# Statistics, normalising and value stores of the input projections, in another order

**Profile.** One profiled execution on the slowest core, in us unless ns is written; L12 is line 12 of the kernel. 1 busy time (PEld: TensorE's weight loads), 2 busy tenths in 40 slices (PEclk: granted clock), 3 DMA queues, 4 the chain that ended last, 5 costly groups with the idle time before them and its releaser, 6 DMA issues.

```text
span 2399.5 us, 33673 instructions; the slowest of 8 cores (2375.1 to 2399.5 us)
## 1 busy us (share of the span) xinstructions
PE 2152.5 (90%) x11952; PEld 990.8 (41%) x11952; DVE 1220.9 (51%) x1201; ACT 1213.6 (51%) x1701; POOL 522.9 (22%) x590
## 2 busy tenths in 40 slices
PE   4989887978999999999997998789889999999995
PEld 1433443443434444444443444444433444444442
DVE  3443454454338870787054536443435497339823
ACT  1313786655565631666223177785456555245531
POOL 1100111110103440344010111111200245215520
PEclk9988998999999999999998988889999999999998
DMA  9656222553424454456466552144622445535633
GB/s 210 128 94 154 66 59 69 143 89 48 62 37 72 74 86 67 84 105 119 71 124 141 114 136 71 28 156 69 102 35 45 66 71 90 76 54 110 120 55 100
DMA packets 152386, 215.95 MB, mean 90 GB/s; under 512 B 60576, under 2 KB 83360, under 8 KB 152224
## 3 DMA queue, kind: packets, MB, share of 16 engines
q0 software_dynamic: 72448, 122.79, 34.7%
q1 hardware_dynamic: 79776, 91.00, 12.3%
HBM read 296.19 MB, written 23.07 MB: 133 GB/s over the span
## 4 chain that ended last, share of the span: by engine, by line
PE 60%; ACT 10%; SPq 9%; DVE 8%; issue 7%; DMA 5%; POOL 1%; DVEq 0%; ACTq 0%; POOLq 0%
PE psum L335 30%; PE psum L1264 13%; SPq L595 5%; PE psum L324 3%; SPq L1033 2%; PE psum L705 2%; PE psum L667 2%; PE psum L673 2%; PE psum L207 2%; DVE HB L286 1%; PE psum L739 1%; PE psum L219 1%; DVE XA L307 1%; PE psum L692 1%; ACT PP L776 1%
## 5 line engine op out<-in xcount | busy, mean ns | idle before, releaser
L335 PE MATMUL psum<-HB,WS 128*128 128x512 bf16 x1664 | 367.6, 381 | 9.8 <-DVE GT L1321 5.2
L335 PE MATMUL psum<-HA,WS 128*128 128x512 bf16 x1664 | 366.8, 380 | 8.1 <-DMA WS<-w_mq 2.8
L1264 PE MATMUL psum<-G,WD 128*128 128x512 bf16 x1408 | 308.5, 379 | 0.0
L374 ACT ACTIVATE SQY<-psum 128x1024 bf16<-128x1024 f32 x96 | 98.3, 1023 | 368.5 <-PE psum L1264 250.4
L1364 POOL TENSOR_TENSOR G<-GT,UU 128x1024 bf16<-128x1024 f32 x88 | 217.0, 2465 | 199.5 <-ACT GT L1296 126.5
L335 PEld LDWEIGHTS psum<-HB,WS 128*128 128x128 bf16 x1664 | 162.2, 98 | 210.4 <-issue 19.2
L335 PEld LDWEIGHTS psum<-HA,WS 128*128 128x128 bf16 x1664 | 162.2, 98 | 205.7 <-issue 13.5
L1317 DVE SCALAR_TENSOR_TENSOR GT<-psum,PAR,GT 128x1023 f32<-128x1023 f32 x88 | 112.5, 1278 | 243.3 <-ACT GT L1286 242.9
L1264 PEld LDWEIGHTS psum<-G,WD 128*128 128x128 bf16 x1408 | 137.8, 98 | 166.1
L539 DVE TENSOR_TENSOR RT<-psum,CSN 128x512 f32<-128x512 f32 x128 | 81.1, 683 | 176.2 <-PE psum L324 176.1
L324 PE MATMUL psum<-HA,WS 128*128 128x512 bf16 x512 | 126.4, 404 | 23.3 <-ACT RS L231 12.2
(11 more groups left out here) (154 smaller groups left out, 3122.6 us busy)
## 6 DMA issues: line engine op xcount, KB each, us to landing
WS<-w_up POOLq DMA_DIRECT2D x176, 256.0 KB, 4.0
WD<-w_dn POOLq DMA_DIRECT2D x64, 352.0 KB, 4.3
VR<-vd SPq DMA_DIRECT2D x24, 768.0 KB, 5.5
WS<-w_in POOLq DMA_DIRECT2D x64, 256.0 KB, 5.5
XA<-xT SPq DMA_DIRECT2D x16, 512.0 KB, 10.2
XB<-xT SPq DMA_DIRECT2D x16, 512.0 KB, 14.6
WS<-w_out POOLq DMA_DIRECT2D x32, 256.0 KB, 3.9
WS<-w_mkv POOLq DMA_DIRECT2D x32, 256.0 KB, 5.0
```

What stands on the lines that cost most here:

```text
L335: mm = pe.matmul(ps[b + tq], WS[:, s, kc, :], rhs(kc, tq), start=kc == 0, stop=kc == 7)
L374: act.activation(out=SQY[:, slot, :], in_=pair(bk.bank(tile)), func=AF.Square).then_inc(*bk.hit("sq", ("sq", nm, oc)))
L1264: mm = pe.matmul(ps[b + tq], WD[:, n % 3, i, :], G[:, gc, tbs(tq)], start=gc == 0, stop=gc == NGC - 1)
```

**Old kernel.**

| what | us |
|---|---|
| device time, median of 3 (2401.21 to 2404.03) | 2401.5 |
| span of the profiled execution, slowest core (core 4) | 2399.5 |
| spans of the 8 cores | 2375.1 to 2399.5 |
| busy: PE / DVE / ACT / POOL | 2152.5 / 1220.9 / 1213.6 / 522.9 |
| first matmul on HB, first layer / second layer | 129.23 / 1299.76 |
| first matmul of the mixing, first layer / second layer | 213.32 / 1386.67 |

**Reference program.**

```python
def rms_norm(x, g):
    y = x * lax.rsqrt(jnp.mean(jnp.square(x), -1, keepdims=True) + EPS)
    return y * g
for l in range(DEPTH):
    h = rms_norm(x, g_mix_pre[l])
    a_val, a_gate, b_x, b_gate, q, k, v = jnp.split(h @ w_in[l], IN_SPLITS, axis=-1)
    y_a = conformer_conv_mixer(a_val, a_gate, ...)      # starts with u = a_val * sigmoid(a_gate)
    y_b = griffin_recurrent_mixer(b_x, b_gate, ...)
    y_c = dilated_attention_mixer(q, k, v, cos, sin)    # rotates q and k first
    y = jnp.concatenate([y_a, y_b, y_c], axis=-1) @ w_out[l]
    x = x + rms_norm(y, g_mix_post[l])
    ...                                                 # cross-attention, gated ConvFFN
```

**Patch.** The second half's statistics take two chunks a step on ScalarE and TensorE, with a shorter delay. In the second layer VectorE does two chunks of the residual update (`dve_post`) ahead of the rotations and then two after each rotation. The second half's normalising (`dve_pre`) is woven in from the sixth rotation on, three chunks after each, instead of behind the gated products. The value stores are issued by ScalarE's queue, each right after a step of side work, instead of SyncE's.

```diff
--- before.py
+++ after.py
@@ -312,6 +312,16 @@
         for _ in side:
             pass
 
+    def some(side, n):
+        for _ in range(n):
+            next(side, None)
+
+    def by(side, n):
+
+        for i, _ in enumerate(side):
+            if i % n == n - 1:
+                yield
+
 
 
     def pe_proj(pe, tile, w, rhs, events, used=False):
@@ -393,7 +403,7 @@
         if l == 0 and h == 0:
             run(pe_stat_x(pe, (l, "mix_pre", 0)))
         if h == 0:
-            weave.add(pe_stat_x(pe, (l, "mix_pre", 1)), 4)
+            weave.add(by(pe_stat_x(pe, (l, "mix_pre", 1)), 2), 2)
         for i, (g, tq) in enumerate(GROUPS):
             if tq == 0:
                 pe_tiles(pe, l, h, (("b_x", g, 4 + g), ("b_gate", g, 6 + g)))
@@ -432,7 +442,7 @@
         if l == 0 and h == 0:
             run(act_pre(act, (l, "mix_pre", 0)))
         if h == 0:
-            weave.add(act_pre(act, (l, "mix_pre", 1)), 2)
+            weave.add(by(act_pre(act, (l, "mix_pre", 1)), 2), 1)
         for i in range(8):
             if i % 4 == 0:
                 act_b(act, l, h, i // 4)
@@ -444,6 +454,10 @@
                      in_=ps[bk.bank(tile)].rearrange("p (a c d) -> p a c d", a=4, c=2)).then_inc(
                 *bk.hit("vs", ("v_staged", l, blk), ("emptied", tile)))
             weave.tick()
+            for w in bk.due("act", ("v_staged", l, blk)):
+                act.wait_ge(*w)
+            act.dma_start(out=dr["vd"][:, 128 * blk:128 * blk + 128, :].rearrange("a t c -> t a c"), in_=VS[:, blk % 2, :, :]).then_inc(
+                *bk.hit("vd%d" % (blk % 2), ("v_out", l, blk), by=16))
         for ch in range(2):
             for tq in range(2):
                 tb = 2 * h + tq
@@ -485,9 +499,13 @@
             dve_first(dve)
             run(dve_pre(dve, (l, "mix_pre", 0)))
         elif h == 0:
-            weave.add(dve_post(dve, (l - 1, "ffn_post", 1), yf))
+            post = dve_post(dve, (l - 1, "ffn_post", 1), yf)
+            some(post, 2)
+            weave.add(by(post, 2))
         for i, (g, tq) in enumerate(GROUPS):
             for qk in range(2):
+                if h == 0 and (i, qk) == (2, 1):
+                    weave.add(by(dve_pre(dve, (l, "mix_pre", 1)), 3))
                 dve_rope(dve, l, h, g, tq, qk)
                 weave.tick()
         weave.finish()
@@ -506,8 +524,6 @@
                     dve.wait_ge(*w)
                 dve.tensor_tensor(out=UPB[:, ch, 32 + tb * TB:32 + (tb + 1) * TB], in0=ps[bk.bank(tile)], in1=SGT[:, tq, :],
                                   op=ALU.mult).then_inc(*bk.hit("glu", ("glu", l, ch, tb), ("emptied", tile)))
-        if h == 0:
-            run(dve_pre(dve, (l, "mix_pre", 1)))
 
     def dve_taps(dve, l):
 
@@ -597,10 +613,6 @@
                 blk = 8 * h + 2 * i + qk
                 if l and h == 0:
                     sp_store_x(sp, l, 1, blk)
-                for w in bk.due("sp", ("v_staged", l, blk)):
-                    sp.wait_ge(*w)
-                sp.dma_start(out=dr["vd"][:, 128 * blk:128 * blk + 128, :].rearrange("a t c -> t a c"), in_=VS[:, blk % 2, :, :]).then_inc(
-                    *bk.hit("vd%d" % (blk % 2), ("v_out", l, blk), by=16))
 
     def sp_store_x(sp, l, h, c):
         for w in bk.due("sp", ("x", (l - 1, "ffn_post", h), c)):
```

**Predicted.** It took TensorE's waits in both projection stages, from work order and SyncE's queue, as the bound: 12.0 + 11.6 + 7.2 - 3 = about 28 us, giving 2374 us, between 2362 and 2388; chance of faster 0.92.

**Effect.** Change in run time: -1.5%.

| what | before | after |
|---|---|---|
| device time, median (us) | 2401.5 | 2367.7 |
| span of the profiled execution, slowest core (us) | 2399.5 | 2365.5 |
| TensorE busy in that execution (us) | 2152.5 | 2136.4 |

The ratio of the times is 0.985, with a 95% interval of 0.984 to 0.987: some 34 us less. A later measurement of the same two kernels gave 2362.5 us and a ratio of 0.982 (0.978 to 0.986), some 42 us less. Times and ratios leave out the runs in which one half of the chip was clearly slowed by a lower granted clock.

A forecast was written before the change was run, and what follows sets the result against it.

The forecast's parts named there:

- HB and the root: Projection stages: TensorE's waits for the second half's normalised input and the root's bank go, 12.0 us first layer, 11.6 us second.
- The root's lateness: Projection stages: statistics run one chunk per step; with two, the root comes about three value blocks earlier.
- The values and the keys: Second layer's projection: waits for late-staged values (3.8 us) and last rotated keys (3.4 us), 7.2 us, should mostly go.
- The taps start some 15 us sooner: SyncE's queue: taps start with HB and the first products, some 15 us sooner; eight 0.52 us value stores leave each half.
- The price of a later last rotation, 3 us: VectorE ends the last rotation up to 8 us later, delaying the first product whose bank TensorE needs; 3 us taken off.
- The mixing should only shift: The mixing behind the projection stage was to shift only; no gain was counted for it.

**Why the prediction was right, and where its terms were off.**

The cause of the measured gain is that two limits of the same stage, the input projections, were lifted together. One is the order of work: the second half's statistics end in a root (RS), the root is needed by the normalised input (HB), and TensorE waited for both. The other is SyncE's in-order queue, where the value stores stood behind taps and moves. With only the value stores moved to ScalarE's queue the kernel took about 2379 us, with the new order alone 2382.7 us, with both 2362.5 to 2367.7 us, against 2401.5 to 2404 before. By stages the stores alone give 24.2 us, the order alone 20.1, both 39.7: they overlap by some 5 us.

- **HB and the root.** The prediction took off the waits for the normalised input and for the root's bank, 12.0 and 11.6 us. Right: both are gone in both layers, and the first half is 9.8 and 7.9 us shorter (9.8 and 6.7 with the stores left on SyncE's queue). Its 12.0 and 11.6 us are those of one core; the medians over the eight are 11.6 and 11.0 us. With the early statistics kept and the normalising put back behind the products, the HB waits were back (6.9 and 9.6 us) and the kernel took 2374 and 2382 us, as with the stores alone. So the place of the normalising is what takes away the HB waits. The early statistics allow it: in the second layer the root came 78.2 us into the stage before, 16 us after the last rotation, and 59.1 us into it after. The woven normalising without them was not run.
- **The root's lateness.** The prediction put it to the statistics running one chunk per step. That is part of it: the root also stood behind a sigmoid that waited for the first gated product and so for the moved rotations. With only the stores moved the wait stayed, at 3.3 and 5.9 us.
- **The values and the keys.** It counted 3.8 us of waits for values and 3.4 us for the last rotated keys, in the second layer only, and took them off since the queue would be shorter and start sooner. The waits went, and the values' part by the stores alone: ScalarE had waited 47 and 55 us a layer for buffers whose stores stood behind 48 taps and the moves, and no longer does. With the order alone these waits of ScalarE stayed (49 and 52 us), and so did TensorE's for values (4.1 and 5.3 us). Moving the stores frees the buffers and shortens the queue at once; no run takes the two apart. The first layer has the wait for values as well (medians 3.9 and 3.7 us over the cores), and the wait for keys was peculiar to the one core that was read: 3.39 us there, 0.0 to 0.4 us on the other seven. By luck the two errors nearly cancel.
- **"The taps start some 15 us sooner."** Too much. Counted from the first matmul of the second layer's stage (core 4 before, core 0 after) they start 90.0 us in (1196.31 to 1286.33) where they started 97.4 us in (1210.68 to 1308.12): 7.4 us. They no longer wait for HB but for the pads and the products. The queue ends 13 us sooner, since the eight stores left it as well.
- **The price of a later last rotation, 3 us.** The mis-sized term. The prediction held that up to six normalising operations would delay VectorE's last rotation by up to 8 us, and through the moves of SyncE's queue the first gated product, for whose bank TensorE waits. The path was right. But the last rotation ended 75.1 us into the second layer's stage instead of 62.5, 12.6 us later and not 8, because VectorE first stood 5.85 us for the root and only then did its six operations. The wait for the first product is 3.4 and 3.7 us, 7.1 in all, and slower matmuls follow it. With one normalising operation per rotation the wait fell to 0.2 and 1.0 us and the kernel took 2358.8 us.
- **Not counted: new waits.** In the second layer TensorE waits 3.5 us for rotations, where 1.8 us of waits for squares went; in the first it stands 2.2 us ahead of the mixing.
- **"The mixing should only shift."** It became 2.6 and 2.3 us shorter. TensorE's waits for loaded values in it fell from 4.5 us to none in the first layer, but only from 2.3 to 1.9 us in the second. Before, SyncE's queue waited 3.5 us for its own last value store to land before it could load values; with only the stores moved the mixing was 3.9 and 4.6 us shorter. That is not all of it: with the order alone the queue's wait stayed, and the mixing was still 2.7 us shorter in the first layer, though not in the second. What shortened the second layer's stays open.
- **Not counted: slow matmuls behind a wait.** Over the eight cores the same matmuls of the two projection stages took 13 us less (6.9 and 6.4), at a granted clock of 0.98 instead of 0.92 in the second halves. That is more than any other term but the waits for HB.

The sum was 28 us, all of it waits, and 34 to 42 were measured. TensorE's idle time in the two stages fell by 20 us, 8 less than the sum: the late product cost 4 us more, the new waits 4, and HB and the root gave 1 less. What brought the total back above the sum is what it left out, the faster matmuls (13 us) and the mixing (5 us). So the mechanism was right, and that the total came out near is partly luck.

By the Trainium skill, "DMA: Bandwidth & Descriptors", section "Issuing engines are not separate DMA queues", issuing from several engines saves only the sequencer's time to start the DMAs, which it calls usually small beside the transfer. For the queue's own list the traces agree: it became only 5.6 us shorter, from 79.5 to 73.9 us in the second layer's second half. But the kernel took some 25 us less with the stores alone moved, and ScalarE's 47 and 55 us of waits for stores that stood in order behind other work were gone.

**What to carry to other kernels.**

When a stage shows several short waits of the busiest engine, follow each through the in-order engines behind it: here a queue of small moves held a product, the product a sigmoid, the sigmoid a root, and the root the next half's input. Before work is woven ahead of something, look at what the thing displaced releases: with one in place of three normalising operations ahead of each of the last rotations the kernel took 2358.8 us against 2362.5 and 2367.7. Ask of a store in a shared queue which buffer it frees, and who waits for that. And read a wait on all cores before it enters a sum.

**What the runs showed of the hardware.**

After a wait TensorE's matmuls could run slower for some microseconds: 0.326 us each behind a 4.51 us wait, against 0.218 in a stretch without one, with a granted clock of 0.71 over the 25 us that hold the waits for the root and for HB (before, core 4: 1284 to 1309 us). Behind a wait of 2.59 us they took 0.254 us each (changed kernel, core 0, 48 matmuls), behind one of 1.70 us 0.220 (one normalising operation per rotation, core 0, 40 matmuls). So a term taken from waits alone can be too small, by an amount that these runs do not make a rule of.

In the first layer the changed kernel has a wait of 2.18 us on all eight cores just ahead of the mixing's first matmul, which the kernel before has not. It is put down to moves on some cores and to nothing on others, and it is the same to the hundredth on each, so a transfer is unlikely. Every other kernel with the early statistics has it on at least seven of the eight cores, also with the stores or the normalising put back; the kernel with only the stores moved has it on none. TensorE's queue passes twelve semaphore waits before that matmul, one each 0.106 us. In the changed kernel the first of them starts 1.27 us ahead of the matmul, 0.9 us after the projection's last matmul ended; before, it started 2.57 to 3.87 us ahead, while those matmuls still ran. So some 1.3 of the 2.18 us is the passing of these waits. Why they come so late was not tested.
